# Feed-forward up projection with the weights as stationary operand and both parts of x moving

**Trace summary.** How to read it: one execution, slowest core, us unless ns; L and a number is a source line. 1 busy time by engine, 2 the same in 40 slices (tenths; PEclk the granted TensorE clock), 3 DMA queues, 4 the chain that set the end, 5 groups by cost and what they waited for, 6 DMA issues and landing times.

```text
span 2023.8 us, 26278 instructions
## 1 busy us (share of the span) xinstructions
PE 1982.0 (98%) x9424; PEld 1636.1 (81%) x9424; DVE 1166.7 (58%) x1636; ACT 1043.1 (52%) x1592; POOL 42.3 (2%) x102
## 2 busy tenths in 40 slices
PE   7999999999999999999999998999999999999998
PEld 5888778888888878788888887888888888778887
DVE  4555655555655585655565557565555556646554
ACT  5444545444544465544454456554455446535443
POOL 1000000000100000000000000000000000000000
PEclk9999999999999999999999999999999999999999
DMA  6555533655556553455655544255556555425553
GB/s 209 188 186 186 171 121 103 199 185 190 176 188 188 163 186 126 146 187 187 189 185 187 187 149 138 86 167 187 187 166 208 187 187 185 147 84 166 187 187 114
DMA packets 242712, 342.21 MB, mean 169 GB/s; under 512 B 11981, under 2 KB 194906, under 8 KB 242650
## 3 DMA queue, kind: packets, MB, share of 16 engines
q1 hardware_dynamic: 242272, 341.34, 52.2%
q10 hardware_dynamic: 378, 0.02, 0.0%
HBM read 340.27 MB, written 1.05 MB: 169 GB/s over the span
## 4 chain that ended last, share of the span: by engine, by line
PE 93%; DVE 3%; ACT 2%; DMA 1%; issue 0%; SPq 0%; POOLq 0%; POOL 0%; ACTq 0%; DVEq 0%
PE psum L427 84%; PE psum L575 2%; DVE wlo L414 2%; ACT whi L400 1%; PE psum L811 1%; PE psum L458 1%; PE psum L765 1%; PE psum L831 1%; PE psum L1405 1%; PE psum L710 0%; PE psum L775 0%; DMA raw<-in_ffn_wi 0%; PE psum L834 0%; PE psum L1379 0%; PE psum L1075 0%
## 5 line engine op out<-in xcount | busy, mean ns | idle before, releaser
L414 DVE SCALAR_TENSOR_TENSOR wlo<-raw,gains,whi 128x512 fp32r<-128x512 f32 (+2 forms) x900 | 611.8, 743 | 353.7 <-ACT whi L400 353.6
L427 PE MATMUL psum<-whi,xT_hi 128*128 128x512 f32 (+1 forms) x1960 | 777.6, 397 | 18.0 <-DVE wlo L414 7.2
L427 PE MATMUL psum<-whi,xT_lo 128*128 128x512 f32 (+1 forms) x1960 | 763.1, 389 | 0.0
L427 PE MATMUL psum<-wlo,xT_hi 128*128 128x512 f32 (+1 forms) x1960 | 761.1, 388 | 0.0
L400 ACT ACTIVATE whi<-raw,gains 128x512 fp32r<-128x512 f32 (+2 forms) x900 | 570.0, 708 | 72.1 <-PE psum L427 66.1
L427 PEld LDWEIGHTS psum<-whi,xT_hi 128*128 128x128 f32 x1960 | 368.9, 188 | 93.8 <-DVE wlo L414 16.5
L427 PEld LDWEIGHTS psum<-whi,xT_lo 128*128 128x128 f32 x1960 | 368.5, 188 | 77.5
L427 PEld LDWEIGHTS psum<-wlo,xT_hi 128*128 128x128 f32 x1960 | 369.2, 188 | 70.7
L410 DVE TENSOR_TENSOR wlo<-raw,whi 128x2048 fp32r<-128x2048 f32 x100 | 229.2, 2292 | 139.6 <-ACT whi L396 139.6
L396 ACT ACTIVATE whi<-raw 128x2048 fp32r<-128x2048 f32 x100 | 191.5, 1915 | 186.6 <-PE psum L427 186.6
L427 PE MATMUL psum<-whi,hidT_hi 128*128 128x512 f32 x640 | 249.7, 390 | 0.0
(11 more groups left out here) (169 smaller groups left out, 824.8 us busy)
## 6 DMA issues: line engine op xcount, KB each, us to landing
raw<-in_ffn_wi SPq DMA_DIRECT2D x352, 512.0 KB, 4.6
raw<-in_ffn_wo SPq DMA_DIRECT2D x176, 512.0 KB, 4.2
raw<-in_sb_w_in SPq DMA_DIRECT2D x48, 512.0 KB, 4.6
raw<-in_ml_w_in SPq DMA_DIRECT2D x24, 512.0 KB, 4.6
raw<-in_sb_w_out SPq DMA_DIRECT2D x16, 512.0 KB, 4.1
raw<-in_ml_w_out SPq DMA_DIRECT2D x8, 512.0 KB, 4.1
raw<-in_mla_w_out SPq DMA_DIRECT2D x8, 512.0 KB, 4.2
raw<-in_mla_w_in SPq DMA_DIRECT2D x4, 512.0 KB, 4.2
```

Of the source, the lines that this page charges most:

```text
L414: last = dve.scalar_tensor_tensor(wlo[:, slot, r], raw[:, slot, r], gain_col(p.gain + k), hi[:, r], op0=ALU.mult, op1=ALU.subtract)
L427: m = pe.matmul(dst, a, b[:, slot, cols], start=first and n == 0, stop=last and n == 2)
```

**Old kernel.**

| what | value |
|---|---|
| median of 3 runs | 2028.73 us (2024.99 to 2029.39) |
| the profiled execution, its own time | 2025.79 us |
| its span in the trace | 2023.8 us |
| TensorE clock granted | 0.999 of full |
| DMA, share of 16 engines' span | 52.2% |
| chain that ended last | PE 93%, DVE 3%, ACT 2%, DMA 1% |
| of it on line 427, the three matmuls of a product | 84% |
| of it on line 575, the transposes of hid | 2% |

**Computes.**

```python
def rmsnorm(x, g):
    y = x * lax.rsqrt(jnp.mean(x * x, axis=-1, keepdims=True) + EPS)
    return y * g

def swiglu(x, wi, wo):                  # wi: 1024 x 5632, wo: 2816 x 1024
    gate, up = jnp.split(x @ wi, 2, axis=-1)
    return (jax.nn.silu(gate) * up) @ wo

for i in range(DEPTH):                  # 4 layers
    h = h + 0.5 * swiglu(rmsnorm(h, ln_ffn1[i]), ffn1_wi[i], ffn1_wo[i])
    h = h + mixer(rmsnorm(h, ln_mix[i]))
    h = h + 0.5 * swiglu(rmsnorm(h, ln_ffn2[i]), ffn2_wi[i], ffn2_wo[i])
return rmsnorm(h, ln_final)
```

**Change tried.** In the feed-forward's up projection the weights become the stationary operand: of each 128-row tile and each block of 128 hidden columns, the high part is loaded once and both parts of x move past it in one matmul of 512 columns (high of x into one half of a PSUM bank, low of x into the other half), and the low part is loaded once and the high part of x moves past it, 256 columns. The result has hidden columns on the partitions and tokens along the row, which is the form that the down projection needs as its stationary operand. The two halves of a bank have to be added: ScalarE copies the low half, VectorE adds the other. The norm factor, now one number for each column, is made a row on all partitions by a matmul of ones with a diagonal matrix, and GpSimd multiplies it in, before and after Silu. The fills at the change of sub-layer go through both token tiles of one half of the width first, and have PSUM banks of their own.

```diff
-GROUPS = [(t, nh) for t in range(TT) for nh in range(HALVES)]
+GROUPS = [(t, nh) for nh in range(HALVES) for t in range(TT)]
+FILL_BANK = (0, 1, 2, 7)
...
-        xT_hi = sb("xT_hi", [P, KD, SEQ], F32R)
-        xT_lo = sb("xT_lo", [P, KD, SEQ], F32R)
-        hid = sb("hid", [P, TT, FC])
-        silu = sb("silu", [P, TT, FC])
+        xT = sb("xT", [P, KD, 2, SEQ], F32R)
+        xT_hi, xT_lo = xT[:, :, 0, :], xT[:, :, 1, :]
+        hid = sb("hid", [P, 2, SEQ])
+        silu = sb("silu", [P, 2, SEQ])
+        low = sb("low", [P, 2, 2, SEQ])
+        gate_in_T = sb("gate_in_T", [P, 2, SEQ])
...
         def norm_fill(pe, j, g):
-            q = norm_fill0(j) + g
...
-            if q >= 2:
-                pe.wait_ge(tr_read, q - 1)
-            fill_pe(pe, h, 7 - g % 2, *GROUPS[g])
+            fill_pe(pe, h, FILL_BANK[g], *GROUPS[g])
...
             norm_split(dve, j, 0)
+            norm_split(dve, j, 1)
             if j:
                 residual(3)
-            norm_split(dve, j, 1)
-            if j == 0:
+            else:
                 converts(dve, convert_dve, 0)
             norm_split(dve, j, 2)
...
-            norm_fill(pe, j, 1)
             norm_fill(pe, j, 2)
             pe.wait_ge(lo_ready, s.piece0 + 1)
-            for t in range(TT):
-                if t:
-                    norm_fill(pe, j, 3)
-                pe.wait_ge(tr_read, q + 2 * t + (2 if whole else 1))
-                m = project(pe, slot, t, UP[0][t], 0, p.tiles, p.cols, True, whole)
-                if whole and t == 0:
-                    m.then_inc(proj_done, 1)
+            if s.kind == "ffn":
+                pe.wait_ge(tr_read, q + 2)
+                up_block(pe, slot, 0, 0)
+                norm_fill(pe, j, 3)
+                up_block(pe, slot, 0, 1)
+                up_block(pe, slot, 0, 2)
+                pe.wait_ge(tr_read, q + 4)
+                m = up_block(pe, slot, 0, 3)
+            else:
+                for t in range(TT):
+                    if t:
+                        norm_fill(pe, j, 3)
+                    pe.wait_ge(tr_read, q + t + 1)
+                    m = project(pe, slot, t, UP[0][t], 0, p.tiles, p.cols, True, False)
...
                 if g == 2 and j < len(subs):
                     norm_fill(pe, j, 0)
+                    norm_fill(pe, j, 1)
             if j < len(subs):
                 first_piece(pe, j)
+        def up_block(pe, slot, part, blk):
+            for k in range(4):
+                w = slice(k * 2 * FC + blk * P, k * 2 * FC + (blk + 1) * P)
+                pe.matmul(psum[:, 4 + blk, :], whi[:, slot, w], xT[:, 4 * part + k, :, :].rearrange("p a n -> p (a n)"),
+                          start=part == 0 and k == 0, stop=False, skip_group_check=True)
+                i = pe.matmul(psum[:, 4 + blk, 0:SEQ], wlo[:, slot, w], xT_hi[:, 4 * part + k, :],
+                              start=False, stop=part == 1 and k == 3, skip_group_check=True)
+            return i
         def ffn_pe(pe, s):
-            n0, b0, f0 = s.piece0, s.block0, s.fill0
-            def up(m, c, part, banks):
+            n0, b0, c0 = s.piece0, s.block0, CHUNKS * s.ffn
+            def up(m, c, part, between=None):
                 pe.wait_ge(lo_ready, m + 3 * c + 1)
-                for t in range(TT):
-                    i = project(pe, m % RING, t, banks[t], 4 * part, 4, 2 * FC, part == 0, part == 1)
-                    if part and t == 0:
+                for blk in range(4):
+                    if part == 0 and blk % 2 == 0:
+                        pe.wait_ge(proj_read, 2 * b0 - 1 + blk // 2 + 2 * c)
+                    i = up_block(pe, m % RING, part, blk)
+                    if part and blk == 1:
                         i.then_inc(proj_done, 1)
+                        if between:
+                            between()
                 i.then_inc(piece_used, 1)
-            def hid_fill(c, q):
-                pe.wait_ge(proj_read, 2 * (b0 + 1) + 2 * c)
-                pe.wait_ge(tr_read, q)
-                for b in range(FC // P):
-                    for t in range(TT):
-                        i = pe.transpose(psum[:, 6, (b * TT + t) * P:(b * TT + t + 1) * P],
-                                         hid[:, t, b * P:(b + 1) * P], ident[:, :])
-                i.then_inc(tr_done, 1)
-            def chunk(c, last=False):
-                if not (isinstance(c, int) and c == 1):
-                    pe.wait_ge(proj_read, 2 * b0 + 2 * c)
-                up(n0 - 1, c, 0, UP[1])
-                hid_fill(c - 1, f0 + c - 1)
-                up(n0, c, 1, UP[1])
+            def chunk(c):
+                up(n0 - 1, c, 0)
+                up(n0, c, 1)
                 m = n0 + 1
                 pe.wait_ge(lo_ready, m + 3 * c + 1)
-                pe.wait_ge(tr_read, f0 + c)
+                pe.wait_ge(hid_lo_done, c0 + c)
                 for g in range(4):
                     i = out_group(pe, m % RING, g, hidT_hi, hidT_lo, 0, isinstance(c, int) and c == 1, False)
-                    if last and g == 1:
-                        hid_fill(c, f0 + c)
                 i.then_inc(piece_used, 1)
             pe.wait_ge(tr_read, norm_fill0(s.index) + 4)
-            up(n0 + 1, 0, 1, UP[0])
+            up(n0 + 1, 0, 1, lambda: rows_pe(pe, s, 0))
             chunk(1)
             with pe.Fori(2, CHUNKS - 1) as c:
                 chunk(c)
-            chunk(CHUNKS - 1, last=True)
-            pe.wait_ge(tr_read, f0 + CHUNKS)
-            last_piece(pe, s, n0 + 3 * CHUNKS - 1, xT_hi, xT_lo, 0)
-        def hidT_views(part):
-            return part[:, 0:FC // P, :].rearrange("p b n -> p (b n)")
+            chunk(CHUNKS - 1)
+            pe.wait_ge(hid_lo_done, c0 + CHUNKS)
+            last_piece(pe, s, n0 + 3 * CHUNKS - 1, xT_hi, xT_lo, 6)
...
+        def hidT(last):
+            return (xT_hi[:, 6:8, :], xT_lo[:, 6:8, :]) if last else (hidT_hi[:, 0:2, :], hidT_lo[:, 0:2, :])
         def ffn_act(act, s):
-            n0, b0 = s.piece0, s.block0
-            def gate(c, banks):
-                for t in range(TT):
-                    if t == 0:
-                        act.wait_ge(proj_done, b0 + 1 + c)
-                    else:
-                        act.wait_ge(piece_used, n0 + 2 if isinstance(c, int) and c == 0 else n0 + 1 + 3 * c)
-                    act.activation(silu[:, t, :], psum[:, banks[t], 0:FC], ACT.Silu,
-                                   scale=rstd[:, t:t + 1]).then_inc(silu_done, 1)
+            n0, b0, c0 = s.piece0, s.block0, CHUNKS * s.ffn
+            def gate_low(c):
+                act.wait_ge(proj_done, b0 + 1 + c)
+                act.activation(low[:, 0, :, :], psum[:, 4:6, SEQ:2 * SEQ], ACT.Copy).then_inc(low_done, 1)
+            def up_low(c):
+                act.wait_ge(piece_used, n0 + 2 if isinstance(c, int) and c == 0 else n0 + 1 + 3 * c)
+                act.activation(low[:, 1, :, :], psum[:, 6:8, SEQ:2 * SEQ], ACT.Copy).then_inc(low_done, 1)
+            def gate(c):
+                act.wait_ge(scaled_done, c0 + 1 + c)
+                act.activation(silu[:, :, :], gate_in_T[:, :, :], ACT.Silu).then_inc(silu_done, 1)
+            def hid_high(c, last=False):
+                if not last:
+                    act.wait_ge(piece_used, n0 + 2 + 3 * c)
+                act.wait_ge(hid_done, c0 + 1 + c)
+                act.activation(hidT(last)[0], hid[:, :, :], ACT.Copy).then_inc(hid_hi_done, 1)
             def chunk(c, last=False):
+                hid_high(c - 1)
                 convert_act(act, ffn_piece(s, "C", c - 1), n0 + 1, c)
-                split_act(act, s.fill0 + c - 1, psum[:, 6, :], hidT_views(hidT_hi))
                 if last:
                     converts(act, convert_act, n0 + 3 * CHUNKS - 1)
                 else:
                     convert_act(act, ffn_piece(s, "A", c + 1), n0 + 2, c)
-                gate(c, UP[1])
+                gate_low(c)
                 if last:
+                    up_low(c)
+                    gate(c)
+                    hid_high(c, True)
                     converts(act, convert_act, n0 + 3 * CHUNKS)
                 else:
+                    gate(c)
+                    up_low(c)
                     convert_act(act, ffn_piece(s, "B", c + 1), n0 + 3, c)
...
-            converts(act, convert_act, n0 + 2, n0 + 3)
-            act.wait_ge(rstd_done, 2 * (s.index + 1))
-            gate(0, UP[0])
+            converts(act, convert_act, n0 + 2)
+            rows_act(act, s, 0)
+            gate_low(0)
+            gate(0)
+            up_low(0)
+            converts(act, convert_act, n0 + 3)
...
         def ffn_dve(dve, s):
-            n0, b0 = s.piece0, s.block0
-            def product(c, banks):
-                for t in range(TT):
-                    dve.wait_ge(silu_done, 2 * CHUNKS * s.ffn + t + 1 + 2 * c)
-                    dve.scalar_tensor_tensor(hid[:, t, :], psum[:, banks[t], FC:2 * FC], rstd[:, t:t + 1],
```

(127 more changed lines are left out.)

**Forecast.** TensorE was taken to bound the kernel, busy 1982.0 of 2023.8 us. Transposes -38, pairs +23 and edges +3 summed to -12 us: 2016 us predicted, range 1988 to 2042, faster 0.64, within 0.2% 0.14, slower 0.22.

**Outcome.** Run time went up by 0.95%.

The changed kernel takes 2047.97 us (median of 4, 2043.62 to 2049.41) against 2028.9 us of the kernel before (median of 4, 2024.99 to 2029.39): a ratio of 1.0095, 95% interval 1.0075 to 1.0115. The profiled execution spans 2046.8 us, before 2023.8.

What follows compares the result with a forecast made beforehand.

Steps and rivals of the forecast that it cites:

- the transposes: Feed-forward loop: removing the four transposes of hid saves 0.43 us in each of 88 chunks, -38 us.
- the pairs: Up pieces: 16 pairs of 512 and 256 columns replace 24 matmuls, 5.59 us instead of 5.46, +23 us over 176.
- the ends: Each sub-layer's last chunk and the changes of sub-layer: longer chain and wait for norm fills, +3 us for all eight.
- The rival that the prediction named: After each 256-column matmul the next weight load shows in full: 2816 pairs, +186 us, about 2200 us; no own chance given.

**Why the prediction was wrong.**

**The measured outcome and its main cause.** The change was forecast to give -12 us and gave +19 (2047.97 against 2028.9 us). What it was to gain in the feed-forward's loop came to nothing: the chunk takes 16.79 us instead of 16.80, since the up projection's pairs (a matmul of 512 columns and one of 256) cost as much extra as the transposes that went had cost. What it added at the start and the end of each feed-forward, 2.44 us times eight, is the whole loss; 1.56 of the 2.44 come from the norm factor's two passes on GpSimd in the first and the last chunk, as the kernel without them showed (2033.81 us, feed-forward 187.54 instead of 189.10 us). In the terms of the forecast's sum, the transposes gave -42 us where it had -38, the pairs cost +41 where it had +23, and the ends cost +19.5 where it had +3. Either of the last two misses alone would have brought the sum near nothing (an estimate from these terms: +2 or 0); together they made it a loss.

**The transposes: right, slightly undersized.** The prediction took 0.43 us a chunk for the four transposes, the gap between two runs of 72 matmuls in the chain. They were worth 0.48: 72 matmuls at 0.2267 us are 16.32 of 16.80, because the ten or so matmuls behind the transposes are slow too (up to 0.234 us to the next one instead of 0.227). With three of four taken out of the kernel before, the chunk fell by 0.33 us and the time from 2026.75 to 1996.04 us. Those 0.33 us were there to be had; the rest of the 0.48 is a subtraction.

**The pairs: the step that failed in the loop.** The prediction priced a matmul by its columns, 0.227 us for 512 and 0.122 for 256 (by a line through 512 and 384), and so an up piece at 5.59 us. The 256-column matmul was even cheaper, 0.117 us. The 512-column matmul, whose price was taken from runs of nothing but 512s, went up to 0.236 on average, 0.232 to 0.241, between short ones. The pair took 0.353 us, the two up pieces 11.29 us instead of 10.88 bare, and the down piece behind them 5.50 instead of 5.44, since its first ten or so matmuls are slow as well: +0.47 us a chunk where +0.26 was forecast. So 0.48 removed and 0.47 added. Some 0.2 of the 0.47 are there at the best price too, because a 256-column matmul takes 0.119 us in a run of its kind, more than half of 0.227; the dearer long matmuls are the rest. With the short matmuls at 384 columns the long one still took 0.232 us, and with matmuls in runs of four 0.229 to 0.234: it got dearer in each of the three mixes tried, so that 256 columns being too few for the next load cannot be the whole reason. The rival that the prediction named, a load of 0.188 us showing in full behind each short matmul (+186 us), did not happen: with it a pair would take 0.227 + 0.188 = 0.415 us, and it took 0.353.

**The ends of a feed-forward: the second step that failed.** The prediction gave the edges +3 us for all eight; they cost 19.5. It saw that the longer chain behind the up projection has half a chunk of time in the loop, and in the loop that held: with GpSimd's passes taken out the chunk stayed at 16.79 us. It named the last chunk and the change of sub-layer as tight, and gave the first chunk no price. In the first chunk there is no down projection to hide behind. The timelines after, of ScalarE, GpSimd, VectorE and TensorE, show the chain there:

```profile
540.03 0.59 ACT L632 ACTIVATE low<-psum 128x512 f32<-128x512 f32 x1
...
541.43 1.29 POOL L729 TENSOR_TENSOR gate_in_T<-gate_in_T,rows 128x512 f32<-128x512 f32 x1 [5.33 <-DVE gate_in_T L684]
...
542.76 0.63 ACT L640 ACTIVATE silu<-gate_in_T 128x512 f32<-128x512 f32 x1 [2.13 <-POOL gate_in_T L729]
...
543.29 0.58 ACT L636 ACTIVATE low<-psum 128x512 f32<-128x512 f32 x1
...
543.77 2.55 ACT L417 ACTIVATE whi<-raw,gains 128x512 fp32r<-128x512 f32 x4
...
546.36 2.74 DVE L431 SCALAR_TENSOR_TENSOR wlo<-raw,gains,whi 128x512 fp32r<-128x512 f32 x4 [0.79 <-ACT whi L417]
...
549.15 0.50 PE L583 MATMUL psum<-xT,whi 128*128 128x512 f32 x1 [1.12 <-DVE wlo L431]
```

ScalarE sits for 2.13 us until the gate has been summed and scaled, and only then converts the next weight piece, for which TensorE waits 1.12 us. Moving that conversion ahead of the gate, on VectorE ahead of the up halves' sum too, did not help (2051.39 us): the wait went over to that sum, which frees the banks. Without GpSimd's passes the wait fell to 0.36 us. In the last chunk the same chain holds back ScalarE's conversion of the next sub-layer's first piece, VectorE's share of it stands in front of the residual, and TensorE's transposes of h wait 0.47 us for that. The timeline after:

```profile
521.04 5.01 ACT L417 ACTIVATE whi<-raw,gains 128x512 fp32r<-128x512 f32 x8
...
523.62 2.74 DVE L431 SCALAR_TENSOR_TENSOR wlo<-raw,gains,whi 128x512 fp32r<-128x512 f32 x4 [1.76 <-ACT whi L417]
...
526.28 1.88 DVE L523 SCALAR_TENSOR_TENSOR h<-psum,h 128x512 f32<-128x512 f32 x3
...
527.02 1.25 PE L475 MATMUL psum<-ident,h 128*128 128x128 f32 x8 [0.47 <-DVE h L523]
```

Without GpSimd's passes that stretch took 6.74 us instead of 7.54, against 6.71 before the change. The 0.88 us that are left of the 2.44 lie in the first pieces: 0.36 is what stays of the wait for the next weight piece, about 0.4 the place where the matmuls that make the norm row stand between the pairs of the second piece (it takes 6.04 us instead of 5.65 in the loop), and about 0.1 the first piece with its wait for the last fill. This part was read from the traces and not tried.

**The two causes are separate.** With the matmuls in runs of four the kernel took 6.9 us less than the changed one, without GpSimd's passes 14.2 less, with both 23.0 less: 2025.02 us, level with the kernel before (ratio 0.9989). A feed-forward became 0.94, 1.56 and 2.56 us shorter. The pairs took away the gain, the chain at the ends made the loss.

**What stays open.** Why a long matmul between short ones steps 5 to 14 ns later. In the first chunk, behind the matmuls that make the norm row, the same pairs in the same order took 0.346 us, the sum of the two steps in runs of their own (0.227 and 0.119). The timeline of TensorE after shows four pairs there in 1.39 us:

```profile
543.71 0.39 PE L583 MATMUL psum<-xT,whi 128*128 128x512 f32 x1
...
545.10 0.39 PE L583 MATMUL psum<-xT,whi 128*128 128x512 f32 x1
```

Idle time alone does not decide it: behind the wait of 1.12 us, in the next piece, the pairs took 0.354 us in some feed-forwards and 0.347 in others. With 384 columns in the second matmul it is the first chunk that is slow, 0.413 us a pair instead of 0.407 in the loop. No run shows what decides between the paces.

**What to carry to other kernels.**

A matmul's step read from a uniform run is a price for that run. Where an edit makes lengths alternate, allow for the long ones getting dearer (here by 4% beside 256 columns), and weigh that against the gain when the gain is as small. A longer chain that fits well into the steady loop has to be priced again at the first and last turn, where the work that hid it is missing, and multiplied by the number of such ends. A chain of waits that runs through an engine with long stretches of "issue" is not proof that this engine sets the pace: look whether the busiest engine waits at all, or take that engine's work away.

**What the hardware showed beyond that.**

- Matmuls of 512 columns step at 0.227 us among themselves and at 0.236 on average (0.232 to 0.241) next to matmuls of 256 columns, 0.232 next to 384. The short ones keep to 0.117 and 0.175. The first ten or so 512s behind such a stretch are slow as well (a down piece 5.50 us instead of 5.44), and so are those behind four transposes. The Trainium skill, page "TensorE: Matmul & The Clock Gate", section "Back-to-back issue gap", gives an isolated gap of N/2.4 + 2.5 ns, and about 131 ns for 512 columns in a sustained stream. By the formula the two matmuls would take 216 and 109 ns, 325 for a pair (an estimate from the page's figure). The traces here agree with neither, with 353 ns for the pair and 227 for a 512 in a uniform run, and the measurement decides.
- VectorE's conversion of 512 columns, which reads two tensors from SBUF, took 747 ns on average without GpSimd's passes and 917 with them; four of them beside two passes took 4.81 us instead of 2.74. One that began during a pass took 1.78 us, one that began ahead of it 0.74; the passes, which began during a conversion, took 1.73 and 1.62 us instead of 1.29. The Trainium skill, page "SBUF — State Buffer", section "SBUF: two separate sides", says that a port pair shared by VectorE and GpSimd is locked for the whole instruction when VectorE has two SBUF inputs and GpSimd reads SBUF. The trace agrees, with these numbers.
